# The first expert choice ahead of the last output product, and sixteen u rows ahead of the first v rows

### What is the reference?

```python
x = x + g1 * (mix @ w_out[l])
h2 = _rmsnorm(x, norm2_g[l]) * (1.0 + sc2) + sh2
# _peer, for each chunk hc of 128 tokens (SEQ = 256: two chunks, the kernel's tiles t = 0, 1):
q = (hc @ wq).reshape(PEER_CHUNK, PEER_HEADS, PEER_QDIM)
s1 = jnp.einsum('chd,nd->chn', q[..., :half], k1)
s2 = jnp.einsum('chd,nd->chn', q[..., half:], k2)
v1, i1 = lax.top_k(s1, PEER_TOPK)
v2, i2 = lax.top_k(s2, PEER_TOPK)
cand = (v1[..., :, None] + v2[..., None, :]).reshape(PEER_CHUNK, PEER_HEADS, PEER_TOPK * PEER_TOPK)
sc, ci = lax.top_k(cand, PEER_TOPK)
e = (jnp.take_along_axis(i1, ci // PEER_TOPK, axis=-1) * PEER_KEYS
     + jnp.take_along_axis(i2, ci % PEER_TOPK, axis=-1))
gw = jax.nn.softmax(sc, axis=-1)
hid = jnp.einsum('chkd,cd->chk', u[e], hc)
act = jax.nn.gelu(hid, approximate=False) * gw
return jnp.einsum('chk,chkd->cd', act, v[e])
```

### Which lines change?

The load of the first chunk of query weights goes to the other early buffer and is asked for after the output weights. TensorE makes query 0 and its scores of tile 0 between the third and fourth output product. VectorE makes choose(0, 0) before the fourth addition, and experts(0) before choose(0, 1). ScalarE's copies are put in the matching order, and tile 1's transposes go to the banks of tile 0. GpSimd asks for the u rows of groups 0 and 1, then the v rows of group 0, and alternates from there on; the wait for the second query product moves from the fifth u row to the first v row.

```diff
--- before.py
+++ after.py
@@ -45,7 +45,7 @@
 B_CONV, B_CMP, B_MOD, B_OUT, B_PEER = (BANKS_AFTER[i - 1] for i in (CH_IN, CH_CMP, CH_MOD, CH_OUT, CH_PEER))
 SPARE = CH_PEER + 3
 EARLY = range(CH_MOD, CH_MOD + 6)
-EARLY_PLACES = [*EARLY, CH_PEER]
+EARLY_PLACES = [*EARLY, None, CH_PEER]
 RING_CHUNKS = [i for i in range(len(CHUNKS)) if i != SPARE and i not in EARLY_PLACES]
 B_RWKV, B_Q, B_KV = B_CONV + 2, B_CONV + 6, B_CONV + 8
 K_PE = 3
@@ -55,6 +55,11 @@
 def nth_reduced(i):
 
     return i + 1 if i < CH_IN else CH_IN + i - CH_MOD + 1
+
+
+def hT_bank(i, t):
+
+    return 4 + 2 * t if i == 0 else 4
 
 
 def chosen_at(t, h):
@@ -386,7 +391,7 @@
                             n = EARLY_PLACES.index(i)
                             if i == CH_PEER:
 
-                                sp.wait_ge(z_ready, 1)
+                                sp.wait_ge(y_psum, 1)
                             elif n >= 2:
 
                                 sp.wait_ge(w_reduced, nth_reduced(i - 2))
@@ -440,8 +445,6 @@
                             n = (CH_IN + 2, CH_IN + 3, CH_IN + 5).index(i)
                             for j in (0, 1):
                                 load_chunk(EARLY[2 * n + j])
-                        if i == CH_OUT:
-                            load_chunk(CH_PEER)
                         if i in EARLY_PLACES:
                             continue
                         load_chunk(i)
@@ -450,6 +453,7 @@
                             sp.wait_ge(gain_used, 1)
                             sp.dma_start(gain[:, :], a["norm2_g"][L].to_broadcast([P, D])).then_inc(gain_in, 16)
                         if i == CH_PEER - 1:
+                            load_chunk(CH_PEER)
 
                             sp.wait_ge(streamed, B_OUT + 1)
                             for j, name in enumerate(("peer_k1", "peer_k2")):
@@ -524,15 +528,20 @@
                     for g in range(NG):
                         pool.wait_ge(idx_ready, g + 1)
                         for k in range(GROUP):
-                            if g == 0 and k == 4:
-
-                                pool.wait_ge(streamed, B_PEER + 2)
                             gather(u_rows, u_ring, u_landed, u_used, g, k)
-
-                            if k == GROUP - 1 and g < NG - 1:
-                                copy_indices(g + 1)
-                            if g:
+                            if g == 0 and k == GROUP - 2:
+                                copy_indices(1)
+                            if g > 1:
+                                if k == GROUP - 1 and g < NG - 1:
+                                    copy_indices(g + 1)
                                 gather(v_rows, v_ring, v_landed, v_used, g - 1, k)
+                        if g == 1:
+
+                            pool.wait_ge(streamed, B_PEER + 2)
+                            for k in range(GROUP):
+                                if k == GROUP - 1:
+                                    copy_indices(2)
+                                gather(v_rows, v_ring, v_landed, v_used, 0, k)
                     for k in range(GROUP):
                         gather(v_rows, v_ring, v_landed, v_used, NG - 1, k)
 
@@ -554,7 +563,7 @@
                         for b in banks:
                             act.wait_ge(hT_psum, 2 * (T * i + t) + b + 1)
                             act.activation(hT3[:, 4 * b:4 * b + 4, t * P:(t + 1) * P],
-                                           bank[4 + 2 * t + b][:, :].rearrange("p (k s) -> p k s", k=4),
+                                           bank[hT_bank(i, t) + b][:, :].rearrange("p (k s) -> p k s", k=4),
                                            ACT.Copy).then_inc(hT_ready, 1)
 
                     def modulation(j, b):
@@ -748,13 +757,17 @@
                     act.wait_ge(kT_psum, 1)
                     act.activation(peer_kT, bank[0][:, 0:2 * P].rearrange("p (i n) -> p i n", i=2), ACT.Copy)\
                        .then_inc(kT_ready, 1)
+                    q_psum = [bank[2 + i][:, :].rearrange("p (i s) -> p i s", i=2) for i in range(2)]
+                    act.wait_ge(q0_psum, 1)
+                    act.activation(peer_q[0][:, :, 0:P], q_psum[0][:, :, 0:P], ACT.Copy).then_inc(q0_ready, 1)
+
+                    def h_copy(t):
+                        act.activation(h_psum[t][:, :], tok3[:, t, :], ACT.Copy).then_inc(h_copied, 1)
+
+                    h_copy(0)
                     act.wait_ge(x_added, 4)
                     squares(1, 1)
                     root(1, 1)
-
-                    q_psum = [bank[2 + i][:, :].rearrange("p (i s) -> p i s", i=2) for i in range(2)]
-                    act.wait_ge(q0_psum, 1)
-                    act.activation(peer_q[0][:, :, 0:P], q_psum[0][:, :, 0:P], ACT.Copy).then_inc(q0_ready, 1)
                     hT_copies(1, 1, (0,))
 
                     def query_copy(h):
@@ -784,13 +797,9 @@
                                            scale=act_w[:, b * GROUP + k:b * GROUP + k + 1])\
                                .then_inc(diag_ready, 1)
 
-                    def h_copy(t):
-                        act.activation(h_psum[t][:, :], tok3[:, t, :], ACT.Copy).then_inc(h_copied, 1)
-
+                    exponentials(1, slice(0, TOPK))
                     query_copy(0)
-                    h_copy(0)
                     query_copy(1)
-                    exponentials(1, slice(0, TOPK))
                     query_copy(2)
                     for h in range(PEER_HEADS):
                         experts(2 * h, 0)
@@ -838,7 +847,8 @@
                     def hT_copies(i, t):
                         dve.wait_ge(hT_psum, 2 * (T * i + t) + 2)
                         dve.tensor_copy(hT3[:, 4:8, t * P:(t + 1) * P],
-                                        bank[5 + 2 * t][:, :].rearrange("p (k s) -> p k s", k=4)).then_inc(hT_ready, 1)
+                                        bank[hT_bank(i, t) + 1][:, :].rearrange("p (k s) -> p k s", k=4))\
+                            .then_inc(hT_ready, 1)
 
                     def reduce_chunk(i):
 
@@ -1149,7 +1159,8 @@
 
                     dve.wait_ge(copied, B_CMP + 2)
                     gain_and_scale(1)
-                    for n in range(B_OUT, B_PEER):
+
+                    def add_out(n):
                         t, i = (n - B_OUT) // 2, (n - B_OUT) % 2
                         cols = slice(i * 512, (i + 1) * 512)
                         dve.wait_ge(streamed, n + 1)
@@ -1159,7 +1170,9 @@
                         if i == 1:
                             mean_square(1, t)
                             normed(1, t)
-                    hT_copies(1, 1)
+
+                    for n in range(B_OUT, B_OUT + 3):
+                        add_out(n)
 
 
                     def pick(v_out, i_out, scores, rest):
@@ -1250,11 +1263,17 @@
 
                     dve.sem_inc(u_used, RING)
                     choose(0, 0)
+                    add_out(B_OUT + 3)
+                    hT_copies(1, 1)
                     normalise(1, slice(0, 1))
                     for h in range(PEER_HEADS):
+                        if h == 0:
+
+                            experts(0, 0, 0)
                         if h < PEER_HEADS - 1:
                             choose(0, h + 1)
-                        experts(2 * h, 0, 0)
+                        if h:
+                            experts(2 * h, 0, 0)
                         choose(1, h)
                         if h == PEER_HEADS - 1:
                             dve.sem_inc(choice_ready, TG)
@@ -1283,7 +1302,7 @@
                         for b in range(2):
                             for j in range(4):
                                 kc = 4 * b + j
-                                ins = pe.transpose(bank[4 + 2 * t + b][:, j * P:(j + 1) * P],
+                                ins = pe.transpose(bank[hT_bank(i, t) + b][:, j * P:(j + 1) * P],
                                                    tok3[:, t, kc * P:(kc + 1) * P], ident[:, :])
                             ins.then_inc(hT_psum, 1)
 
@@ -1658,6 +1677,32 @@
                             update(i)
 
 
+                    def query_products(h, t0, t1):
+                        for j in range(2):
+                            c0 = (h % 2) * 256 + j * P
+                            for k in range(KC):
+                                ins = mm(bank[2 + h % 2][:, j * SEQ + t0:j * SEQ + t1],
+                                         weights(CH_PEER + h // 2, k)[:, c0:c0 + P],
+                                         hT3[:, k, t0:t1], start=(k == 0), stop=(k == KC - 1))
+                        return ins
+
+                    def score_products(h, t, b):
+                        for i in range(2):
+                            at = (2 * t + i) * P
+                            ins = mm(bank[b][:, at:at + P], peer_q[h % 2][:, i, t * P:(t + 1) * P],
+                                     peer_kT[:, i, :], start=True, stop=True)
+                        return ins
+
+                    def first_query():
+
```

(32 more changed lines are left out.)

### What did one profiled run look like?

One profiled execution on the slowest core, in us unless ns is written; L12 is line 12 of the kernel. 1 busy time (PEld: TensorE's weight loads), 2 busy tenths in 40 slices (PEclk: granted clock), 3 DMA queues, 4 the chain that ended last, 5 costly groups with the idle time before them and its releaser, 6 DMA issues. The chain is left out here.

```text
span 2055.8 us, 19039 instructions
## 1 busy us (share of the span) xinstructions
PE 1691.6 (82%) x5841; PEld 909.2 (44%) x5841; DVE 1322.7 (64%) x3030; ACT 447.8 (22%) x1032; POOL 1009.1 (49%) x1196
## 2 busy tenths in 40 slices
PE   5999989788887777777769999868899777777776
PEld 3887756344532222222238877454454222222222
DVE  4864565989897644444349555569889875444443
ACT  1132331222222211111111323312222222111112
POOL 2000001677777777777320000027777777777772
PEclk8987999899999999999989789999999999999998
DMA  8760035999999999999796601269999999999996
GB/s 299 271 230 9 18 106 188 363 409 409 407 402 408 409 410 409 410 410 410 311 328 228 231 1 51 76 232 403 405 409 405 398 410 409 409 410 410 409 410 262
DMA packets 210033, 646.71 MB, mean 315 GB/s; under 512 B 19012, under 2 KB 30624, under 8 KB 209952
## 3 DMA queue, kind: packets, MB, share of 16 engines
q0 software_dynamic: 147456, 536.94, 65.9%
q1 hardware_dynamic: 62496, 108.78, 15.1%
HBM read 644.59 MB, written 1.05 MB: 314 GB/s over the span
## 5 line engine op out<-in xcount | busy, mean ns | idle before, releaser
L1721 PE MATMUL pair<-scratch,nsa 128*128 128x512 f32 x2048 | 981.3, 609 | 272.3 <-DMA scratch<-in_peer_v_dram,idx_cur 232.6
L1228 DVE CUSTOM_DVE_ANT_0 scratch<-scratch,pair 128x1024 f32<-128x1024 f32 x512 | 608.6, 1219 | 335.5 <-DMA scratch<-in_peer_u_dram,idx_cur 331.5
L1721 PEld LDWEIGHTS pair<-scratch,nsa 128*128 128x128 f32 x2048 | 356.8, 190 | 888.1 <-ACT nsa L783 460.4
L510 POOL DMA_INDIRECT scratch<-in_peer_u_dram,idx_cur x512 | 487.5, 952 | 179.0 <-issue 130.9
L510 POOL DMA_INDIRECT scratch<-in_peer_v_dram,idx_cur x512 | 482.3, 942 | 168.4 <-issue 126.4
L783 ACT ACTIVATE nsa<-ident,act_w 128x128 f32<-128x128 f32 x512 | 204.7, 401 | 917.5 <-PE pair L1721 889.9
L520 POOL COPY idx_cur<-idx_all 128x8 int32<-128x8 int32 x64 | 13.0, 203 | 647.2 <-DVEq L1209 647.0
L1328 PE MATMUL pair<-hT,wring 128*128 128x256 f32 x640 | 144.3, 388 | 0.0
L1328 PEld LDWEIGHTS pair<-hT,wring 128*128 128x128 f32 x640 | 124.9, 196 | 18.7 <-issue 1.0
L1298 PE MATMUL pair<-wring,cT 128*128 128x512 f32 x72 | 40.5, 698 | 29.9 <-DMA wring<-in_ada_w_dram 29.9
L1670 PE MATMUL pair<-wring,mixT 128*128 128x512 f32 x128 | 56.3, 596 | 5.4 <-DVE mixT L1125 3.7
(11 more groups left out here) (315 smaller groups left out, 1583.5 us busy)
## 6 DMA issues: line engine op xcount, KB each, us to landing
wring<-in_ada_w_dram SPq DMA_DIRECT2D x24, 1024.0 KB, 7.4
scratch<-in_ada_w_dram SPq DMA_DIRECT2D x24, 1024.0 KB, 10.5
wring<-in_w_in_dram SPq DMA_DIRECT2D x20, 1024.0 KB, 7.3
wring<-in_w_out_dram SPq DMA_DIRECT2D x8, 1024.0 KB, 6.3
wring<-in_peer_wq_dram SPq DMA_DIRECT2D x8, 1024.0 KB, 6.3
scratch<-in_peer_u_dram,idx_cur POOLq DMA_INDIRECT x512, 8.8
scratch<-in_peer_v_dram,idx_cur POOLq DMA_INDIRECT x512, 9.1
scratch<-in_peer_wq_dram SPq DMA_DIRECT2D x4, 1024.0 KB, 7.3
```

Of the source, the lines that this page charges most:

```text
L510: pool.indirect_dma_start(ring[:, k, :], None, table, bass.IndirectOffsetOnAxis(ap=idx_cur[:, at:at + 1], axis=0))\
L1228: dve.tensor_tensor_reduce(out=row, in0=row, in1=h_psum[t][:, :], scale=1.0, scalar=0.0, op0=ALU.mult, op1=ALU.add, accum_out=hid[:, b * G ...
L1721: ins = mm(bank[2 * t + c][:, :], diag[k % 2], v_ring[:, k, c * 512:(c + 1) * 512], start=False, stop=False, skip_group_check=True)
```

### What were the times without the change?

| What | Value |
|---|---|
| device time, median of 3 runs | 2048.94 us (2047.6 to 2056.73) |
| the profiled execution's time | 2057.48 us |
| its span | 2055.8 us |
| TensorE busy | 1691.6 us (82%) |
| VectorE busy | 1322.7 us (64%) |
| GpSimd busy | 1009.1 us (49%) |
| HBM read | 644.59 MB, of which the gathers 536.94 MB |
| 512 u gathers, issue on GpSimd | 487.5 us, 952 ns each |
| 512 v gathers, issue on GpSimd | 482.3 us, 942 ns each |
| 512 dot products on VectorE (L1228) | 608.6 us, 1219 ns each |
| 2048 matmul instructions of the v sum (L1721) | 981.3 us, 609 ns each |

### Faster or slower?

Change in run time: +0.91%.

The changed kernel took 2073.13 us in the median of 4 runs (2070.62 to 2075.34), the kernel before 2048.27 us on the same chip (2046.82 to 2056.73). The medians lie 24.9 us apart, but the runs of before scatter by 9.9 us and those of the change by 4.7. The size is therefore read from the recorded ratio of the fast runs: 1.0091, 95% interval 1.0071 to 1.0111, which is 18.6 us of 2048.27 (14.5 to 22.7). The change is slower, by about 0.9%.

What follows compares the result with a forecast made beforehand. The prediction took DMA to bound the expert stage. A 25th gather 6.1 us late plus 1 to 2 us for TensorE's clock made 7.5 us a layer, 15 us in two: 2064 us, range 2055 to 2073.

Steps and rivals of the forecast that it cites:

- DMA binds, and what counts is when the stream becomes continuous, at the 25th gather: Expert stage: queues 1.03 busy at 408 GB/s from 380 to 400 us; 25th gather forecast at 390.8 against 384.73.
- The first gather goes out 8.7 us earlier: Expert stage: the first choice starts near 328.8 instead of 337.52, so the first gather goes out 8.7 us earlier.
- Tile 1's last addition slides by 8.5 us, and norm, transposes and queries with it: VectorE: the addition waits for the first choice, starting near 338.4 instead of 329.86; the work behind slides by 8.5 us.
- VectorE waits for the gelu: First group's experts: gelu follows query 2's copy at 368.8, so the second choice starts near 369.4.
- The 24 gathers ahead of it are out by 371: Expert stage: the 24 gathers before the 25th are out by 371, and DMA then runs dry.
- TensorE restarts at half clock, 1 to 2 us a layer: TensorE idles some 8 us ahead of tile 1's late transposes and may restart at half clock: 1 to 2 us more.
- The sum: Both layers: 6.1 us late gather plus 1 to 2 us of clock, together 7.5 us a layer, 15 us: 2064 us.
- The strongest way to the other side: VectorE not held by the gelu: second choice near 361, 25th gather at 382, about 6 us gained in two layers, 2043 us.

### Why was the prediction right, and which term was too small?

The direction and the path were right. The changed kernel took 1.0091 of the time before. The main cause is that VectorE's second choice now stands behind the gelu of the first group of experts, and that this gelu stands behind ScalarE's copy of query 2, which has slid by 11.45 us: 8.45 by the late addition of tile 1, 3.0 by TensorE's half clock. With only the first group's gelu and diagonals put ahead of that copy the kernel took 1.0000 (0.9987 to 1.0012) of the time before.

- *DMA binds, and what counts is when the stream becomes continuous, at the 25th gather.* Right. That gather came 8.74 us later in layer 0, counted from the start of the output products as the 80.74 and the like below, and the last v gather 9.25 us later. From the 25th gather (the first u row of the third group) to the last v gather it took 626.7 us before and 627.2 in the changed kernel, and 627.1 both with the gelu moved (80.74 to 707.83) and with TensorE kept busy (86.04 to 713.14). So the end follows that gather. Where the half microsecond comes from stays open. It is not simply a stream that has run dry: with VectorE's new order alone in the kernel before, GpSimd also stood for 9.17 us ahead of the 25th gather, and from there it took 626.5 us.
- *The first gather goes out 8.7 us earlier.* Right: 8.9 us. It is worth nothing, since the rings hold 8 u rows and 8 v rows; once those and the first refill of the u ring are asked for, GpSimd waits for VectorE to free buffers again. Even with the gelu moved, the 25th gather was no earlier than before (80.74 against 80.30).
- *Tile 1's last addition slides by 8.5 us, and norm, transposes and queries with it.* Right for the addition: 8.45 us. What stands behind the transposes slid by 3.0 more, 11.45 at the copy of query 2.
- *VectorE waits for the gelu.* Right, the trace has it as one wait of 10.28 us. The gelu came 67.3 us after the products (369.31 less 302.00) where 64.4 was forecast (368.8 less the 304.43 of before), and the 3.0 us of the clock are the difference: with TensorE kept busy it came at 64.3. Its inputs were ready at 359.38 (the eighth dot product, 358.16 and 1.22 us). The Trainium skill, "PSUM — Partial Sum Buffer", section "Engine vs sequencer instructions", calls the queues of ScalarE and VectorE strict FIFO; by that rule a ready gelu can't pass a waiting copy, and this trace agrees, with 9.9 us from ready inputs to the gelu, in 8.2 of which ScalarE stood idle.
- *The 24 gathers ahead of it are out by 371*, which is 66.6 us after the products. Nearly true of 23 of them, out by 67.3; the last went at 77.8, after an index copy that stands ahead of it and waits for the second choice. It cost nothing, as the 25th had a later wait.
- *TensorE restarts at half clock, 1 to 2 us a layer.* This is the term that was mis-sized: it cost 3.0 us. The forecast worked its 1 to 2 us out from no row. TensorE was idle for 8.79 us, and the granted clock was 0.50 from the transposes at 341.81 until past 348 us, through most of query 0's second part. The eight transposes took 1.97 us and the 32 products behind them 5.96; at full clock they took 1.09 and 3.84, in the kernel before and in the run with dummy products in the idle stretch. There the clock was 1.00, the 25th gather came 3.0 us earlier, and the ratio was 1.0050 (1.0027 to 1.0073). The Trainium skill, "TensorE: Matmul & The Clock Gate", section "What's actually happening", has an idle level of 1.2 GHz and a busy one of 2.4; 0.50 and 1.00 in these rows are those two.
- *The sum.* Forecast were 7.5 us a layer, 6.1 without the clock and about 1.5 for it. Measured were 9.25 and 9.14: in layer 0 5.7 without the clock (8.74 less 3.0), 3.0 for it, and 0.5 behind the 25th gather. Forecast for the kernel were 2064 us within 2055 to 2073. The median of 2073.13 lies a tenth of a microsecond outside; 2048.27 times 1.0091 is 2066.9, inside.
- *The strongest way to the other side*, VectorE not held by the gelu, was forecast at 2043 us. The run with the gelu moved is that case: the second choice started 0.5 us behind the key scores. It gained nothing. The forecast had given it 2.7 us of gain a layer (384.73 less 382); the half clock takes 3.0, and that sum had left it out.

The new order on VectorE is not by itself the loss: the kernel before with that order alone took 1.0012 (0.9998 to 1.0026) of its time. The slide with the gelu out of the way took 1.0000. What the slide costs with VectorE's old order no run has; by an estimate from the rows the late key scores would hold the 25th gather to 89.2 us after the products, as late as the 89.04 measured. So the slide is what is paid for, the gelu is the way by which it reaches the gathers here, and moving the gelu helps because the first group's dot products already stand ahead of the second choice. The order of the gathers has no part in it: put back alone in the changed kernel it left 1.0083 (1.0061 to 1.0104).

### What carries over to other kernels?

A stream that is bound by a ring is not helped by an earlier start, if the same engine that frees the ring pays for it: find the last wait ahead of the gather that ends the hole (here the 25th), and move that. Before a consumer is put ahead of other work on its engine, follow what it waits for through the written order of every other engine; here one copy in front of the gelu kept it back for 9.9 us after its inputs were ready. And a gap that a change opens on TensorE can have a second price behind it: here, after 8.79 us, 3.0 us of longer transposes and products at half clock.

### What did the runs show of the hardware?

- TensorE's granted clock was already at the lower level when the transposes began after 8.79 us of idleness; an idle stretch of 2.39 us at the same place in the kernel before left it at 1.00.
- A table load on ScalarE took 1.28 us, and the gelu behind it started 0.01 us after its end (368.02 and 1.28, then 369.31), with the copy ahead of it ended at 368.00. The Trainium skill, "ScalarE: Activation LUTs", section "What ACT_TABLE_LOAD costs", gives 1283 ns for the load, with which the trace agrees, and another 1380 ns of drain, which these rows do not show; the measurement decides here.
- Early gathers share DMA with the query weights that are still coming in: DMA was 1.04 busy at 404 GB/s from 336 to 364 us, and the last megabyte of those weights took 20.2 us from issue to landing instead of 12.5. It is half of the weights of heads 6 and 7, which are used much later.
